# A fused two-block transformer kernel: new orders in the mixer, cross attention and router, and at the joints of the later layers

## The edit

All four compute engines and SP get new orders at many places; two inputs are laid out differently by the host, and one PE operation is replaced. In the order of the program:

1. Mixer: mem is transposed after the first conditioning, exponentials stand ahead of copies, taps of the convolution come after the loop, the HGRN squares are made by ACT, and mixout's half 0 starts with the convolution's half of y.
2. Cross attention: scores two units ahead over four banks, and values one unit after the turn. Router: additions, norms and turns tile by tile.
3. Experts: each expert matrix is stored so that a partition's part is contiguous (2 MB per matrix as before). ACT makes the first high part of na k inside the last expert pair.
4. na bias: two DMAs of 1 MB a layer in place of 32 of 64x4x64; `reverse` and its matmul (L827) go, DVE adds the bias to the scores in PSUM.
5. MLA heads: squares of the next key tile ahead of scaling this one.
6. diff: conditionings 4 and 5 move from the layer's end into the attention loop (units 19 and 23 in layer 0; 3 and 7 in layer 1); the gain goes onto z (POOL); squares and gating of a finished tile stand in the loop.
7. All branches: the split of branch weights ahead of the turned rows. Layer end: y's last tile turned behind the gate rows; out weights' high part under gm; in layer 0 the last half in two groups of tiles with the next layer's norms and turns inside.

```diff
 # PE, mixer
+        if n == 0:
+            for t in range(TT):
+                turn_normed("mem", t)
...
+    for t in range(TT):
+        bank = k.bank_of["mixout", 0, t] = gemm_bank(k.x_added, "mixout", 0, t)
+        for c in halves_of_y[0]:
+            nc.tensor.matmul(bank, k.t_out[:, c, P * t:P * t + P], wt[:, c, :], start=(c == 0), stop=False)
         wait(k.hgrn_normed, t)
         transposes(("hgrn", t), [k.o[:, t, P * h:P * h + P] for h in range(HEADS1)], (k.yt_ready, t))
 # PE, cross attention
+    cross_scores(1)
+    for n in range(len(units) + 1):
+        if n + 2 < len(units):
+            cross_scores(n + 2)
+        if n < len(units):
+            cross_turn(n)
+        if n >= 1:
+            cross_values(n - 1)
 # ACT, mixer
+    for t in range(TT):
+        level_exp(t)
+        wait(k.gemm_done, "mix", 5, t)
+        activate(k.v[:, t, :], k.bank_of["mix", 5, t], ACT.Copy).then_inc(k.mix_read.sem, k.mix_read.step(5, t))
+    for n, part, dst, func in [(0, 6, k.silu_g, ACT.Silu), (1, 1, k.cc, ACT.Copy)]:
+        conditioning_rows(0, n)
+        level_exp(2 * n + 2)
+        level_exp(2 * n + 3)
 # SP, experts and bias
-        return [w["w_gate_flat"], w["w_up_flat"]][part][bass.ds(e * D, D), :].rearrange("(k p) n -> p k n", p=P)
+        return [w["w_gate_flat"], w["w_up_flat"], w["w_down_flat"]][part][bass.ds(e * P, P), :]
...
-                    src = bass.AP(tensor=at.tensor, offset=at.offset, ap=[[1, 64], [127, 4], [1, 64]])
-                    dst = k.bias[64 * r:64 * r + 64, t, h, :].rearrange("p (a b) -> p a b", a=4)
-                    sp.dma_start(dst, src).then_inc(k.bias_loaded, 16)
+            sp.dma_start(k.bias[:, t, :, :].rearrange("p h n -> p (h n)"), w["bias_rows"][l, t]).then_inc(k.bias_loaded, 16)
 # PE and DVE, na
-                    for j in range(2):
-                        nc.tensor.matmul(banks[j][:, TOK:2 * TOK], k.reverse, k.bias[:, t - 2, u0 + j, :], start=False, stop=True)\
-                            .then_inc(k.scores_done.sem, k.scores_done.step(branch, l, t, u0 + j))
+                if branch == "na" and t >= 2:
+                    if (t, u) == (2, 0):
+                        wait(k.bias_ready, l)
+                    then(v.tensor_tensor(bank[:, TOK:2 * TOK], bank[:, TOK:2 * TOK], k.bias[:, t - 2, u, :], ALU.add))
 # DVE, mla keys
+                latent_key_squares(order[0])
+                for n, t in enumerate(order):
+                    if n + 1 < len(order):
+                        latent_key_squares(order[n + 1])
+                    latent_key_scaled(t)
 # weight order
-            if branch == "diff" and l + 1 < LAYERS:
-                add_conditioning(l + 1, range(4))
+            if branch == "diff":
+                if l + 1 < LAYERS:
+                    add_conditioning(l + 1, range(4))
+                add_conditioning(l, range(4, 6))
             for half in range(2):
                 add_split(("gm", l, b, half), C_GM + 1024 * b + 512 * half, 512, "gm", l, b, half, 3)
-        add_conditioning(l, range(4, 6))
 # every engine, diff
+def conditioning_steps(l):
+    todo = [(l + 1, n) for n in range(4)] if l + 1 < LAYERS else []
+    return {4 * i + 3: step for i, step in enumerate(todo + [(l, 4), (l, 5)])}
 # DVE, diff
+            def out_squares(t):
+                then(v.tensor_tensor(sq, o4, o4, ALU.mult))
+                then(v.tensor_reduce(k.ss[:, 0:4], sq, X_AXIS, ALU.add))
...
+            def gate_normed(t):
+                wait(k.rstd_ready, "o", l, t)
+                wait(k.z_scaled, l, t)
+                for h in range(4):
+                    at = k.o[:, t, P * h:P * h + P]
+                    ins = v.scalar_tensor_tensor(out=at, in0=at, scalar=k.ss[:, h:h + 1], in1=k.sz[b][:, t, P * h:P * h + P],
+                                                 op0=ALU.mult, op1=ALU.mult)
...
+                if branch == "diff" and n >= 9 and todo[n - 2][1] == UNITS - 1:
+                    out_squares(todo[n - 2][0])
+                if branch == "diff" and 13 <= n < len(todo) and todo[n - 6][1] == UNITS - 1:
+                    gate_normed(todo[n - 6][0])
 # POOL, diff
+            normed_out = {("gm", 0, 2, 0, "s0"): (0,), ("gm", 0, 2, 0, "s1"): (), ("gm", 0, 2, 1, "s0"): (1,),
+                          ("gm", 1, 2, 1, "s0"): (2,)}
             for key in [*halves("gm", l, b, 0), ("gm", l, b, 1, "s0")]:
+                for t in normed_out.get(key, ()):
+                    power(4, "o", l, t)
 # ACT, branch joint
             for half in range(2):
                 act.wait_ge(k.branch_w_loaded[half], 16 * (len(BRANCHES) * l + b + 1))
                 activate(k.branch_hi[half], k.branch_w[half], ACT.Copy)\
                     .then_inc(k.branch_high.sem, k.branch_high.step(l, b, half))
+            for t in tiles_of(l, "q"):
+                wait(k.turned, "o", l, b, t)
+                activate(k.og_hi[:, :, P * t:P * t + P], k.bank_of["o", l, b, t].rearrange("p (c t) -> p c t", c=4), ACT.Copy)\
+                    .then_inc(k.branch_turned.sem, k.branch_turned.step(l, b, t))
 # PE, layer end
+        for t in tiles_of(l, "q")[:-1]:
+            turn_y(t)
         for n in (4, 5):
-            conditioning(l, n)
...
+        turn_y(3)
...
+            gemm_split(("out", l, 1), 512, out_groups(1, (0, 1)), lhs=(k.y_hi, k.y_lo), last=False)
+            gemm_split(("out", l, 1), 512, out_groups(1, (2, 3)), lhs=(k.y_hi, k.y_lo),
+                       middle=lambda: turn_h(l + 1, 0), between=lambda t: turn_h(l + 1, 1) if t == 2 else None)
```

More of the change, by code:

```diff
@@ L799, in scores @@
                 bank = k.bank_of[branch, l, t, u] = use("S%d" % (n % 2), k.probs_ready, branch, l, t, u)
-                biased = branch == "na" and t >= 2
                 mm = nc.tensor.matmul(bank[:, 0:keys], k.qt[0:dim, u, P * t:P * t + P], k.kt[0:dim, u, 0:keys],
-                                      start=True, stop=not biased)
-                if biased:
-                    if (t, u) == (2, 0):
-                        wait(k.bias_ready, l)
-                    mm = nc.tensor.matmul(bank[:, TOK:2 * TOK], k.reverse, k.bias[:, t - 2, u, :], start=False, stop=True)
+                                      start=True, stop=True)
                 mm.then_inc(k.scores_done.sem, k.scores_done.step(branch, l, t, u))
@@ L1029, in scalar_program @@
                 .then_inc(k.mix_read.sem, k.mix_read.step(part, pair))
-    for n in range(4, len(LEVELS)):
-        level_exp(n)
-        if n % 2:
-            conditioning_rows(0, n // 2)
+    conditioning_rows(0, 2)
+    level_exp(6)
+    level_exp(7)
+    conditioning_rows(0, 3)
+    for t in range(TT):
+        wait(k.pv_done, "hgrn", t)
+        activate(k.level_d[:, 512 * t:512 * t + 512], k.bank_of["hgrn out", t], ACT.Square)\
+            .then_inc(k.hgrn_squared.sem, k.hgrn_squared.step(t))
     for n in range(2):
@@ L1077, in scalar_program @@
             .then_inc(k.cross_out.sem, k.cross_out.step(t, h))
+    wait(k.lam_dots, 0)
+    activate(k.lam2, k.lam2, ACT.Exp).then_inc(k.lam_exp.sem, k.lam_exp.step(0))
+    cross_exp(0)
+    cross_exp(1)
+    for n in range(len(units) + 1):
+        if n < len(units):
+            cross_turned(n)
+        if n + 2 < len(units):
+            cross_exp(n + 2)
+        if n >= 1:
+            cross_out(n - 1)
     wait(k.ada_ready, 0)
@@ L1341, in rstd, with row_squares_of @@
         wait(k.rstd_ready, *key)
-    def norm(what, tile, src):
+    def row_squares_of(what, tile, src, at):
         slot = tile % 2
@@ L1514, in vector_program @@
     level_diff(1)
+    for t in range(TT):
+        ht_out("mem", t, P * t, col("mem_norm", 0, 8))
     for n in range(0, len(LEVELS), 2):
@@ L1953, in vector_program @@
                                 k.og_hi[at].bitcast(F32), ALU.subtract).then_inc(k.og_split.sem, k.og_split.step(l, b, t))
-            for half in range(2):
-                wait(k.branch_high, l, b, half)
-                v.tensor_tensor(k.branch_lo[half], k.branch_w[half], k.branch_hi[half].bitcast(F32), ALU.subtract)\
-                    .then_inc(k.branch_split.sem, k.branch_split.step(l, b, half))
+            if branch == "diff" and l + 1 < LAYERS:
+                finish_conditioning(l + 1)
             for n, (half, t) in enumerate([(half, t) for half in range(2) for t in tiles_of(l, "q")]):
@@ L1985, in vector_program @@
                     .then_inc(k.gate_ready.sem, k.gate_ready.step(l, n, who))
+        low_y(3)
         wait(k.gate_ready, l, 5, "x")
-        for half in range(2):
-            for t in tiles_of(l, "q"):
-                wait(k.gemm_done, "out", l, half, t)
-                wait(k.turned, "y", l, t, half)
-                tmp = k.y[:, t, 512 * half:512 * half + 512]
-                at = all_rows(t)[:, 512 * half:512 * half + 512]
-                then(v.tensor_tensor(tmp, k.bank_of["out", l, half, t],
-                                     k.gates[:, 0 if t >= 2 else 1, 512 * half:512 * half + 512], ALU.mult))
```

(24 more changed lines are left out.)

405 lines of the change are left out of this document (243 added, 162 removed).

## The program it belongs to

```python
def first_block(x, mem, ...):
    x = x + parallel_mixer(rms_norm(x, mix_norm), w_in, conv_w, lb, hgrn_norm, w_out)
    x = x + memory_cross_attention(rms_norm(x, xattn_norm), rms_norm(mem, mem_norm), w_q, w_kv, w_o)
    x = x + hierarchical_moe(rms_norm(x, ffn_norm), ...)   # 16 experts, top 2 of one group of 4
    return rms_norm(x, final_norm)

def second_block(x, c, ctx, c_ctx, ...):
    for l in range(2):
        shift, scale, gate = split(silu(c) @ w_ada[l] + b_ada[l], 3)       # the same with c_ctx for ctx
        h = rms_norm_2(x, norm_g[l]) * (1.0 + scale) + shift               # hc from ctx
        (na_q, na_k, na_v, m_q, m_k, m_v, d_q, d_k, d_v, z, gm) = mixer_inputs(h, ...)   # per-head norms inside
        o_na = neighbourhood_attend(...)     # 8 heads; context keys, and neighbours with the bias rpb
        o_mla = softmax_attend(...)          # 8 heads of 96, rotated
        o_diff = diff_finish(diff_attend(...), subln_g, lam_init)   # 4 heads x 2 maps, rms norm, gain
        y = sum(sigmoid(gm_b) * ((o_b * silu(z_b)) @ w_br[b]) for b in (na, mla, diff))
        x_new = x + gate * (y @ w_out[l])
        # ctx is updated in the same way, in layer 0 only
```

## The kernel as it stood

| | before |
|---|---|
| median of 3 runs, us | 2003.12 (2000.22 to 2006.96) |
| profiled execution, us | 2008.15 |
| its span, us | 2006.3 |
| mean granted PE clock | 0.947 |
| busy: PE, DVE, ACT, POOL | 1765.3, 744.9, 546.0, 492.9 us |
| DMA | 269.22 MB in 142077 packets |

### Profiler output for the unedited kernel

How to read it: one execution, slowest core, us unless ns; L and a number is a source line. 1 busy time by engine, 2 the same in 40 slices (tenths; PEclk the granted TensorE clock), 3 DMA queues, 4 the chain that set the end, 5 groups by cost and what they waited for, 6 DMA issues and landing times.

```text
span 2006.3 us, 21554 instructions
## 1 busy us (share of the span) xinstructions
PE 1765.3 (88%) x8402; PEld 1271.7 (63%) x8402; DVE 744.9 (37%) x1467; ACT 546.0 (27%) x941; POOL 492.9 (25%) x276
## 2 busy tenths in 40 slices
PE   7787997789998699999979999879869998799887
PEld 6575665444343487779657887567648785578674
DVE  3233111321221734422455342663354414444452
ACT  1210003000000233422354132531233432443432
POOL 0120000000000514014440253300441434516613
PEclk9898999799999799999989999989979999799999
DMA  7542330589999333013201124413513223033333
GB/s 284 198 146 98 126 126 1 193 303 392 396 392 385 64 105 105 1 45 98 64 21 64 62 86 147 148 43 105 135 42 128 83 78 127 22 105 105 127 116 105
DMA packets 142077, 269.22 MB, mean 134 GB/s; under 512 B 22688, under 2 KB 27040, under 8 KB 141984
## 3 DMA queue, kind: packets, MB, share of 16 engines
q1 hardware_dynamic: 141984, 267.92, 38.3%
HBM read 266.86 MB, written 1.05 MB: 134 GB/s over the span
## 4 chain that ended last, share of the span: by engine, by line
PE 72%; DVE 11%; POOL 5%; issue 5%; ACT 4%; DMA 2%; POOLq 0%; SPq 0%; DVEq 0%; ACTq 0%
PE bank L389 9%; PE bank L390 9%; PE bank L391 9%; PE bank L447 6%; PE bank L459 6%; PE bank L684 5%; PE bank L844 5%; PE bank L470 5%; PE bank L704 3%; PE bank L925 2%; PE bank L927 2%; PE bank L926 2%; PE bank L659 2%; PE bank L801 2%; POOL split_ring L2052 2%
## 5 line engine op out<-in xcount | busy, mean ns | idle before, releaser
L389 PE MATMUL bank<-split_ring,h_hi 128*128 128x512 f32 (+2 forms) x896 | 348.7, 389 | 19.8 <-DVE h_lo L1379 8.7
L390 PE MATMUL bank<-split_ring,h_hi 128*128 128x512 f32 (+2 forms) x896 | 345.7, 386 | 0.0
L391 PE MATMUL bank<-split_ring,h_lo 128*128 128x512 f32 (+2 forms) x896 | 345.3, 385 | 0.0
L2052 POOL TENSOR_TENSOR split_ring<-weights_qt_kt,split_ring 128x2048 fp32r<-128x2048 f32 (+2 forms) x38 | 164.2, 4327 | 509.4 <-ACT split_ring L961 509.4
L389 PEld LDWEIGHTS bank<-split_ring,h_hi 128*128 128x128 f32 x896 | 172.0, 192 | 53.6 <-DVE h_lo L1379 9.8
L2022 POOL TENSOR_TENSOR small<-small 128x8 f32<-128x8 f32 (+3 forms) x67 | 73.6, 1098 | 510.9 <-DVE small L1340 510.4
L391 PEld LDWEIGHTS bank<-split_ring,h_lo 128*128 128x128 f32 x896 | 171.7, 192 | 32.0
L390 PEld LDWEIGHTS bank<-split_ring,h_hi 128*128 128x128 f32 x896 | 172.0, 192 | 31.3
L470 PE MATMUL bank<-const,probs 128*128 128x128 f32 x608 | 105.6, 296 | 56.6 <-DVE y L1372 15.3
L459 PE MATMUL bank<-ht,weights_qt_kt 128*128 128x256 f32 x640 | 146.5, 392 | 5.0 <-DVE ht L1363 5.0
L470 PEld LDWEIGHTS bank<-const,probs 128*128 128x128 f32 x608 | 72.8, 149 | 114.6 <-ACT probs L961 58.9
(11 more groups left out here) (244 smaller groups left out, 2402.2 us busy)
## 6 DMA issues: line engine op xcount, KB each, us to landing
weights_qt_kt<-in_w_in SPq DMA_DIRECT2D x60, 1024.0 KB, 5.1
weights_qt_kt<-in_w_gate_flat SPq DMA_DIRECT2D x16, 2048.0 KB, 14.2
weights_qt_kt<-in_w_up_flat SPq DMA_DIRECT2D x16, 2048.0 KB, 18.4
weights_qt_kt<-in_w_down_flat SPq DMA_DIRECT2D x16, 2048.0 KB, 17.2
weights_qt_kt<-in_w_ada SPq DMA_DIRECT2D x12, 2048.0 KB, 8.0
weights_qt_kt<-in_w_in SPq DMA_DIRECT2D x7, 2048.0 KB, 9.6
weights_qt_kt<-in_w_br SPq DMA_DIRECT2D x12, 1024.0 KB, 7.4
weights_qt_kt<-in_w_kv SPq DMA_DIRECT2D x4, 2048.0 KB, 8.1
```

The costliest lines, as they stand in the source:

```text
L389: nc.tensor.matmul(out, h_hi, w_hi[:, c, :], start=(kt == 0), stop=False)
L390: nc.tensor.matmul(out, h_hi, w_lo[:, c, :], start=False, stop=False)
L391: mm = nc.tensor.matmul(out, h_lo, w_hi[:, c, :], start=False, stop=(kt == KT_D - 1))
L2052: g.tensor_tensor(k.split_ring[:, slot, 0:n], k.pool6[:, slot * SLOT:slot * SLOT + n], k.split_ring[:, slot, HALF:HALF + n].bitcast(F32), ...
```

## A guess before measuring

PE itself was taken as the bound (72% of the last chain), with gains only in its waits, half speed or own instructions. Terms summed to 117.1 us, from 2008.15 to 1891.0, 1886 on the median's scale; range 1862 to 1922.

## Measured

The kernel now needs 5.2% less time.

| | before | changed kernel |
|---|---|---|
| median, us | 2004.67 (4 runs, 2000.22 to 2006.96) | 1899.64 (4 runs, 1894.9 to 1904.93) |
| ratio | | 0.9479, 95% interval 0.9448 to 0.9511 |
| profiled execution, span, us | 2008.15, 2006.3 | 1904.93, 1902.5 |

The account below looks back on a forecast made before the run.

Parts of the forecast that it names:

- Parts 4, 6, 7, 8, 10: Gains: expert rows 2.5 us; na bias 10.4; earlier weight split 8.4; MLA heads 11.7; layer ends 28 and 13.
- part 6: na scores: DVE adds the bias instead of PE matmuls; a pair falls from 4.78 to 4.15 us, gain 10.4.
- the circle: Dependent chain: in na maximum, exponential, turn, values, about 4.15 us a pair; in cross attention maximum, exponential, scale, turn.
- Part 1: Mixer level scores: PE's waits for level products and half speed behind them mostly go, 3.8 us wait kept; gain 19.7.
- Part 2: Mixer end and mem: waits for group-normed tiles, mem's transposes and half speed ahead of the keys' projection; gain 15.8 us.
- Part 3: Cross attention: later values hide the wait for turned probabilities, scaled ones still wait, gain 3.8 us; router first norm, 3.7.
- Part 5: First joint: first product some 5 us earlier, and tiles 2 and 3 without most of the scalings' 8.5; gain 10.5.
- Part 9: Diff branch: layer 0 loses 10.4 us as conditionings, squares and gating enter the attention loop; layer 1 changes by 0.
- the stop: Layer 0's diff loop at n=21: DVE gating waits some 10.6 us for tile 1's power, behind POOL's cast and low part.
- Rival (b): Whole kernel: waits come back elsewhere behind the next chain; 1916 us midway, 1952 with all lower bounds; chance 0.27.
- rival (a): Layer 0's diff loop: no stall at n=21, 10.6 us come back, 1875; 1862 with an upper bound; chance 0.17.
- (c): Expert stage becomes bound by DMA because 16 KB rows move slower; some 2023 us at 260 GB/s; chance 0.02.

Follow-up runs that it names:

- the four edits together: Changed kernel with tile 1's output power earlier, cross-attention scaling before maximum, mask work behind tile 3's split, layer 0's bias DMAs later: 1868.9 us, ratio 0.9324.

## Afterwards

### Why the prediction held, and where it missed

**Parts 4, 6, 7, 8, 10**: right in mechanism and within 3 us a term: the DMA wait in the last expert pair, the pair of na units at 4.22, the head norms. In part 6 a pair stayed above PE's 3.81, as taken; that the circle holds it there is argued, since no row of a pair has a wait and no run here tests it. Layer 1's na gave 4.4 of 7.3, as new waits stand in it: tile 3's low part (1.06) and the first turned rows (1.25 and 0.41, where before has 0.25).

**Part 1, a size**: 19.7 for 24.6. The first chain's 3.8 us of wait, which I kept, is hidden too; 17.2 us are ACT's order alone. Half speed went with the waits entirely.

**Part 2, a size**: 15.8 for 18.0; the places that won are those named.

**Part 3, a size and a reason**: 3.8 for 8.1 (and 3.7 for 4.4 at the router). The wait of 1.04 stayed, as said; but values one unit later also starts them directly behind a turn (0.27 us after its start, 0.91 before). And "the circle" was wrong as a bound: one exchange on DVE removes it.

**Part 5, a step that failed**: "The first product starts some 5 us earlier". I had put the idle time to POOL's low part, though the row said that nothing released it; it is there with the low part done 4.4 us ahead, and with the 2 MB of bias in two DMAs it became 6.86, so 1.8 were lost where 5 were to be won. The rest of the part held: of the 8.5 us of the scalings I left 3 for blocks by POOL, and tiles 2 and 3 follow 5.1 nearer to the first product (5.5 forecast), with DVE's low parts held by the mask work as feared.

**Part 9, mechanism right, size wrong**: -10.4 for -19.6. By the experiments the 30.7 us by which the loop grew (94.7 from 64.0) are: conditionings 4.6 (5.8 forecast), squares and gating 10.5 (5), the meeting of the squares with POOL's cast 3.1 (82.2 of the four edits together less 79.1; not in the sum), the stop 12.5 (94.7 less 82.2; 10.6 forecast). In front of the branch product 12.5 came back (11.0), and 1.4 were lost ahead of the loop. So the term that was mis-sized most is squares and gating: "about 5 on DVE" stood there without a row, and they are 9.0 us of DVE's time (48.5 against 39.5 busy). The stop on DVE was 8.5 us and on PE 10.0; the rest of its price lies around it, where the clock is 0.73. The meeting comes and goes between executions, as the ten profiles show, and the one that this sum is held against had it.

The underestimates of parts 1 to 3 (12.1 us) and the overestimates of 5, 9 and 10 (22.4), with 3.0 less from the other parts, cancel in part: that the total is nearer than its terms is luck. Rival (b) had the right kind of cause, waits that come back a step later, at a fraction of its price; rival (a) was refuted by the stop itself, (c) by the experts' stage, 247.1 us after 250.3. The 1862 that stands with (a) needs the upper bounds of parts 3 and 6 together (7.2 and 5.2), not one of them.

The Trainium skill ("SBUF — State Buffer", Who interferes with whom) has the block of part 5 and of the squares: operations with two SBUF inputs, and scalings in a two-port mode, contend with a GpSimd operation that reads SBUF, while one with at most one SBUF input outside those modes doesn't. Here the 128x4 scaling lasted 1.91 us beside a cast of 1.89, the two low parts of h 5.73 for 2.45, and a maximum over PSUM 0.68 beside POOL's low part. The measurements agree.

### What to carry to other kernels

When a wait is moved away from an in-order engine, list what that engine meets next: here POOL's long operations simply found the next DVE operation, and pinning them behind a named step of DVE won 6.4 to 8.2 us. A small operation that somebody waits for belongs ahead of any wait on a transfer in its engine's row; tile 1's power two places later cost 10.5 to 13 us. Work that is put into a loop is priced from rows: squares and gating were taken as 5 us, are 9.0 on DVE, and cost 10.5. Before an in-loop wait is called a circle, try the order of the two operations on the engine that releases it.

### What the runs showed of the hardware

The idle time of PE between the last expert's product and the first of layer 0, behind a branch in its program, is 4.3 to 7.0 us in all traces, with nothing that releases it. It is 6.68 to 7.00 in the nine profiles of kernels that load 2 MB of bias there, and 4.29 and 4.62 in the two that load it later (5.04 in the kernel before). The expert stage repeats to 0.02 us: 247.04 to 247.06 in ten profiles. Tile 1's scaling of 128x4 on DVE takes 0.17 us where it starts 0.06 to 0.15 us ahead of the cast on POOL, and 1.73 to 1.91 where it starts with it or up to 0.18 behind it; in the diff loop that is worth some 3 us.
